# The masks of the delta rule's decays: GpSimd's additions in place of VectorE's maximum and minimum

## The diff under test

The two masks, constants of 128x128 that are 1e30 in size everywhere with one sign or the other, are clipped once at the start to 0 and 1e30 (`C_MSW`) and to 0 and -1e30 (`C_MT`). GpSimd then adds them to the differences, right behind the two subtractions in its phase -3. VectorE's maximum and minimum of phase -2 are gone, and ScalarE's exponentials wait for GpSimd.

```diff
@@ dve_consts
+        dve.e.tensor_scalar(out=cst[:, C_MSW:C_MSW + 128], in0=cst[:, C_MSW:C_MSW + 128], scalar1=0.0, scalar2=None,
+                            op0=ALU.max).then_inc(*up("dve_c", "msw"))
+        dve.e.tensor_scalar(out=cst[:, C_MT:C_MT + 128], in0=cst[:, C_MT:C_MT + 128], scalar1=0.0, scalar2=None,
+                            op0=ALU.min).then_inc(*up("dve_c", "mt"))
@@ act_d
         if f == -1:
-            act.wait_ge(*on("dve_d", "Em", t))
+            act.wait_ge(*on("pool_d", "Em", t))
             act.e.activation(out=EB[:], in_=EB[:], func=AF.Exp, scale=-1.0).then_inc(*up("act_d", "EB", t))
-            act.wait_ge(*on("dve_d", "D4", t))
+            act.wait_ge(*on("pool_d", "D4", t))
@@ dve_d
-        if f == -2:
-            dve.wait_ge(*on("pool_d", "E0", t))
-            dve.e.tensor_tensor(out=H4(EB[:]), in0=H4(EB[:]), in1=B4(cst[:, C_MSW:C_MSW + 128]), op=ALU.max).then_inc(
-                *up("dve_d", "Em", t))
-            dve.wait_ge(*on("pool_d", "D0", t))
-            dve.e.tensor_tensor(out=H4(D4[:]), in0=H4(D4[:]), in1=B4(cst[:, C_MT:C_MT + 128]), op=ALU.min).then_inc(
-                *up("dve_d", "D4", t))
-        elif f == 0:
+        if f == 0:
@@ pool_d, phase -3, behind the two subtractions
+            pool.wait_ge(*on("pool_d", "E0", t))
+            pool.e.tensor_tensor(out=H4(EB[:]), in0=H4(EB[:]), in1=B4(cst[:, C_MSW:C_MSW + 128]), op=ALU.add).then_inc(
+                *up("pool_d", "Em", t))
+            pool.wait_ge(*on("pool_d", "D0", t))
+            pool.e.tensor_tensor(out=H4(D4[:]), in0=H4(D4[:]), in1=B4(cst[:, C_MT:C_MT + 128]), op=ALU.add).then_inc(
+                *up("pool_d", "D4", t))
```

## The computation

```python
gc = jnp.cumsum(g, axis=-1)
incl = jnp.tril(jnp.ones((c, c), dtype=bool))
strict = jnp.tril(jnp.ones((c, c), dtype=bool), k=-1)
decay = jnp.exp(jnp.where(incl, gc[..., :, None] - gc[..., None, :], -jnp.inf))
kb = k * beta[..., None]
lower = jnp.where(strict, jnp.einsum('nbhid,nbhjd->nbhij', kb, k) * decay, 0.0)
a_mat = lower + jnp.eye(c, dtype=lower.dtype)
u = triangular_solve(a_mat, v * beta[..., None])
w = triangular_solve(a_mat, kb * jnp.exp(gc)[..., None])
qk = jnp.where(incl, jnp.einsum('nbhid,nbhjd->nbhij', q, k) * decay, 0.0)
```

## Where the time went without the edit

| | |
|---|---|
| median of 3 executions | 1697.63 us (1696.31 to 1788.1) |
| profiled execution | 1694.93 us, span of its slowest core 1693.4 us |
| spans of the 8 cores | 1667.0 to 1693.4 us |
| TensorE busy in matmuls | 1329.0 us (78%) |
| VectorE busy | 721.0 us (43%) |
| ScalarE busy | 525.0 us (31%) |
| GpSimd busy | 340.9 us (20%) |
| chain that ended last, by engine | TensorE 64%, DMA 10%, VectorE 9%, issue 6%, ScalarE 4%, GpSimd 1% |

### One profiled run, no edit

The page is one execution under the profiler, slowest core; times in us unless marked ns, Lnnn a source line. Parts: engine busy times, 40 slices in busy tenths (PEclk is TensorE's granted clock), DMA queues, the critical chain, the costliest instruction groups (busy, mean ns, idle before and its releaser), DMA issues.

```text
span 1693.4 us, 26990 instructions; the slowest of 8 cores (1667.0 to 1693.4 us)
## 1 busy us (share of the span) xinstructions
PE 1329.0 (78%) x9496; PEld 703.8 (42%) x9496; DVE 721.0 (43%) x1613; ACT 525.0 (31%) x1332; POOL 340.9 (20%) x511
## 2 busy tenths in 40 slices
PE   1288899946755687667988632999899999999997
PEld 1143455423433575453444510235444444444443
DVE  2523345312598744654702968027312222122237
ACT  3431234322466624312424944014211100111114
POOL 3010110132365434211000020030042510134100
PEclk9999899977865557758999965899899999999999
DMA  8510310024412155367300079850044520243204
GB/s 188 164 34 4 63 27 1 5 60 114 109 38 42 43 125 110 76 159 197 110 0 1 2 204 325 287 90 2 13 53 57 71 27 0 26 60 39 35 6 195
DMA packets 117378, 133.78 MB, mean 79 GB/s; under 512 B 25054, under 2 KB 93022, under 8 KB 117215
## 3 DMA queue, kind: packets, MB, share of 16 engines
q1 hardware_dynamic: 63679, 97.94, 19.1%
q0 software_dynamic: 53568, 34.12, 15.5%
HBM read 142.21 MB, written 16.43 MB: 94 GB/s over the span
## 4 chain that ended last, share of the span: by engine, by line
PE 64%; DMA 10%; DVE 9%; issue 6%; SPq 5%; ACT 4%; POOL 1%; DVEq 0%; POOLq 0%; ACTq 0%
PE ps L369 35%; PE ps L2281 10%; PE ps L370 5%; SPq L1378 4%; PE ps L2105 3%; DMA KV_as<-cmk 3%; DMA xin_b<-x_p 2%; PE ps L706 2%; PE ps L1591 1%; DMA ndel_s<-Sn_ds 1%; PE ps L1615 1%; DMA S_ds<-sdel 1%; DVE nxn_m L424 1%; DVE msm_at L1958 1%; DVE pbf_at L1986 1%
## 5 line engine op out<-in xcount | busy, mean ns | idle before, releaser
L2314 DVE TENSOR_TENSOR aT_f<-ps,sgf_f 128x512 bf16<-128x512 f32 (+1 forms) x110 | 62.7, 586 | 256.8 <-ACT sgf_f L2291 256.8
L2281 PE MATMUL ps<-wdn_f,aT_f 128*128 128x512 bf16 (+1 forms) x748 | 162.4, 379 | 3.0 <-DVE aT_f L2314 3.0
L2291 ACT ACTIVATE sgf_f<-ps 128x512 f32<-128x512 f32 (+1 forms) x110 | 54.2, 513 | 338.0 <-PE ps L370 337.9
L369 PE MATMUL ps<-h_f,wg_f 128*128 128x512 bf16 (+1 forms) x770 | 155.8, 339 | 1.8 <-DVE x_x L2323 0.9
L369 PE MATMUL ps<-h_f,wu_f 128*128 128x512 bf16 (+1 forms) x770 | 155.6, 339 | 0.0
L369 PE MATMUL ps<-hT_m,wsl_m 128*128 128x512 bf16 (+2 forms) x742 | 144.4, 332 | 4.2 <-DVE unews_b L655 4.2
L374 POOL DMA_DIRECT2D wg_f<-w_gate x96 | 51.0, 581 | 449.8 <-PE ps L370 322.0
L2281 PEld LDWEIGHTS ps<-wdn_f,aT_f 128*128 128x128 bf16 (+1 forms) x748 | 72.2, 97 | 92.3 <-issue 5.7
L441 PE MATMUL ps<-idb_m,nxn_m 128*128 128x128 bf16 (+1 forms) x424 | 39.2, 247 | 81.0 <-DVE nxn_m L424 57.4
L369 PEld LDWEIGHTS ps<-h_f,wg_f 128*128 128x128 bf16 x770 | 65.9, 98 | 75.9 <-issue 3.7
L369 PEld LDWEIGHTS ps<-h_f,wu_f 128*128 128x128 bf16 x770 | 66.1, 98 | 73.8 <-issue 2.0
(11 more groups left out here) (380 smaller groups left out, 2566.0 us busy)
## 6 DMA issues: line engine op xcount, KB each, us to landing
KV_as<-cmk SPq DMA_DIRECT2D x16, 1024.0 KB, 20.7
KV_as<-cmv SPq DMA_DIRECT2D x16, 1024.0 KB, 5.5
U_u<-upad_up SPq DMA_DIRECT2D x128, 65.8 KB, 2.0
xin_b<-x_p SPq DMA_DIRECT2D x16, 512.0 KB, 4.1
S_ds<-sdel SPq DMA_DIRECT2D x32, 256.0 KB, 3.8
xr_o<-x_p SPq DMA_DIRECT2D x16, 512.0 KB, 4.1
y_p<-x_x SPq DMA_DIRECT2D x16, 512.0 KB, 2.6
wsl_m<-w_in POOLq DMA_DIRECT2D x48, 128.0 KB, 8.6
```

Source lines behind the costliest of these rows:

```text
L369: pe.e.matmul(out, lhsT=lhs(kc), rhs=rhs(kc), start=(kc == 0), stop=False)
L2281: ins = pe.e.matmul(ps[r % 8][:n, :], lhsT=aT[:, k, t * 128:t * 128 + n], rhs=wdn[half][:, k, :], start=(k == 0), stop=(k == 10))
L2291: act.e.activation(out=sgf[q % 2][:, 0:n], in_=ps[(q % 4) * 2][:, 0:n], func=AF.Silu).then_inc(*up("act_f", "sg", q))
L2314: dve.e.tensor_tensor(out=aT[:, gi * 2 + cc, t0:t0 + n], in0=ps[(q % 4) * 2 + 1][:, 0:n], in1=sgf[q % 2][:, 0:n], op=ALU.mult).then_inc(*u ...
```

## On the chip

Run time stayed within half a per cent, up by 0.33%.

The changed kernel takes 1706.09 us, against 1699.62 us for the kernel before, both medians of 20 executions. The ratio is 1.0033, with a 95% interval of 1.0019 to 1.0047, so about 5.6 us more (0.0033 x 1699.6). It is not the quotient of the two medians, because all ratios here leave out executions in which one half of the chip ran at a lower clock.

A forecast was written before the change was run, and what follows sets the result against it. The prediction took a full VectorE to bound the kernel's layer norm stretch, 450 to 590 us. 7.6 us gained less 3.1 us given back made 4.5 us, so 1697.6 us became about 1693 us, range 1684 to 1701 us.

The forecast's parts named there:

- That VectorE bounds the layer norm's stretch: Between 450 and 590 us, layer norm beside the tiles: VectorE full, 44.03 of 50 us, against 28.02 for GpSimd.
- 7.6 us were counted: Seven tiles in the full stretch: about 15.2 us leave VectorE, half of it counted as gained, 7.6 us.
- half of the masks' time is path: In the full stretch the chain steps onto the mask now and then; half of 15.2 us was counted.
- I count a fifth of the 15.5 us, 3.1 us, given back: Fourteen additions, 1.105 us each, in seven tiles delay GpSimd's layer norm subtractions: 3.1 us of about 15.5 us lost.
- in the other nine tiles ... nothing: Tiles outside the full stretch: VectorE has room and masks arrive two steps ahead of use, so no effect.
- The way to the other side: Additions delay layer norm subtractions, engines slow each other on 4-byte data: all 15.5 us on path, 7.6 gained, 1705.5 us.

## Review

### Why the prediction was wrong

The prediction was 1693 us, 4.5 us faster, with a range of 1684 to 1701 us; the kernel came out at 1706.09 us, 5.6 us slower. About 2 us of the distance is the base: 1697.6 us from 3 executions, 1699.62 us from 20.

**The main cause.** GpSimd's additions cost about as much where VectorE is full as VectorE's masks are worth, and in the last five tiles they cost with little to win. Where VectorE is full they cost because they hold VectorE up: with additions that nobody waits for it was busy for 6.9 us more in the layer norm's stretch (95.3 against 88.4 us), without a new instruction. With VectorE's two instructions taken away and nothing in their place the kernel took about 10.5 us less (0.9938 of the time before); with two additions per tile put onto GpSimd that nobody waits for, and VectorE's masks kept, about 10.7 us more (1.0063). The two cancel in that stretch (from the first to the last of GpSimd's subtractions for the layer norm, mean of eight cores): 98.7 us before, 92.0 us without the masks, 104.6 us with the idle additions, 99.1 us in the changed kernel. With the masks moved for tiles 11 to 15 alone the kernel took 5.9 us more (1.0035), as much as the whole change; with those of tiles 0 to 10 alone, 0.9989 of the time before, with an interval of 0.9973 to 1.0004.

**What was right.** That VectorE bounds the layer norm's stretch, and about the size of the gain there: 7.6 us were counted (from 15.2 us for both masks; they took 7.6 and 6.9 us, 14.5 us), and the stretch became 6.7 us shorter (98.7 - 92.0) with the masks gone. That half of the masks' time is path was a guess that came out near.

**The step that failed: "I count a fifth of the 15.5 us, 3.1 us, given back".** The term had GpSimd's additions as time on GpSimd, of which only what delays the layer norm's subtractions reaches the path. In the same stretch they cost 5.9 us as idle additions (104.6 - 98.7) and 7.1 us from the kernel without masks to the changed one (99.1 - 92.0). Two things were mis-sized. The duration was taken from the difference, 1.105 us, but an addition of a repeated mask took 1.33 and 1.29 us there, 18.3 us for fourteen. And above all, the sum had no term for what VectorE loses: while GpSimd works through a row of instructions that read SBUF, VectorE instructions with two SBUF operands stand still. A squaring of the layer norm that takes 0.42 us undisturbed took 3.533 us before, held across GpSimd's two differences, and 6.011 us after, held across four instructions. Part of the 6.9 us by which the idle additions held VectorE fell on its masks, which the changed kernel does not have there. When five memsets per tile (2.6 us, nothing read) took the place of the idle additions, the stretch stayed at 98.8 us and the time at 1.0013. So GpSimd's lateness makes little of this cost; an estimate of 2 us remains, as VectorE was busy for 2.2 us less there than before (86.2 us) and the stretch was no shorter. In the changed kernel itself VectorE was busy for 83.3 us in the stretch, 5.1 us more than without masks (78.2 us); the other 2.0 of the 7.1 us were not tried by themselves. The profile before already showed the holding: the minimum itself took between 0.674 and 1.644 us, and the 1.091 us that the prediction used as its duration was in part this waiting:

```profile
L1231 DVE TENSOR_TENSOR D_d<-D_d,cst_m x16: 674/682/1644, 366.7 to 693.6; 128x512 f32<-128x512 f32 x16
```

**The second failure: "in the other nine tiles ... nothing".** The masks do arrive ahead of use in the late tiles, but GpSimd has other work behind them. The additions of tile 14 stand between the loads of the value weights, which GpSimd issues: eight loads over 10.3 us in place of 7.9 us, and TensorE's wait for the last of them went from 6.8 to 10.5 us (means of eight cores, one execution each). Those of tile 15 hold two small VectorE instructions of the decoding states, 1.116 us each in place of about 0.226 us, 1.8 us together, and TensorE waits for these too. What the loads cost of the kernel's time is not settled: with the masks of tile 14 alone back on VectorE the loads were issued over 7.8 us and the wait was 7.6 us, but the time was 1.0023 (1.0004 to 1.0041) against 1.0033, which does not separate 2.4 us from nothing.

**The way to the other side** that the prediction named, additions ahead of the subtractions and both engines slowing each other, is in part the one that came: VectorE is held, but with the memsets, which make the subtractions as late, the stretch stayed, and the squares that are held longest are of 2-byte data, not of the 4-byte data that it named. That its 1705.5 us lie near the 1706.09 us measured is luck: it put the whole price into the layer norm, where the change comes out even.

**What stays open.** Taking the masks away and adding idle additions give 0.2 us more together, the change 5.6 us; the intervals (about 4 us either way for each of the two runs, 2.4 us for the change) allow the difference. That masks come late to ScalarE does not explain it. In the changed kernel all of ScalarE's waits of over 0.2 us for a masked difference, on every core, lie in tiles 1 to 5: 6.3 us together on the mean of eight cores, 2.1 us before. With tiles 0 to 10 moved they are 8.4 us, and the time is 0.9989. With tiles 11 to 15 moved, where these tiles' masks are on VectorE, they are 7.4 us. The stretch in which TensorE works through the decoding states as they are loaded, from about 586 to 647 us, was not tried. It took 54.3 us before, 56.8 us after, 57.2 us with tiles 0 to 10 moved and 59.1 us with tiles 11 to 15 moved (means), and from 51.8 to 61.9 us from core to core, up to 60.9 us also without late additions; whether late additions lengthen it is not known.

### What to carry to other kernels

Work moved from a full VectorE to an idle GpSimd is not free of VectorE: price it as GpSimd's time plus what VectorE is held by, and look in the profile for VectorE instructions whose longest is many times their median while GpSimd runs a row of instructions. Ask for each tile what stands behind the new work in GpSimd's order, above all the loads that it issues. Here even the move for the tiles in which VectorE is full gained nothing clear of noise (0.9989), and elsewhere it cost.

### What the runs showed of the hardware

- VectorE was held across a whole row of GpSimd instructions, not one: 6.011 us for a 128x512 squaring that began while GpSimd issued two loads and ended after four arithmetic instructions. The Trainium skill (SBUF — State Buffer, section "Summary: rules for kernel authors") has the second one to issue blocked until the first finishes; in this trace it waited longer. In tile 15 an instruction of 64 elements per partition waited for one addition only (1.116 us). What decides between the two was not tried.
- An instruction of 4 elements per partition with a single SBUF operand can be caught as well: 5.766 us, where its shortest took 0.150 us. With memsets in place of additions it took 4.654 us, held across two differences and five memsets.
- GpSimd's memsets of the same total time left the layer norm's stretch at 98.8 us, the additions made it 104.6 us. The longest squaring was 3.110 us with the memsets and 6.011 us with the additions.
- An addition of a 128x128 f32 mask, repeated over four heads, to a 128x512 f32 tile took GpSimd 1.266 us (median), the subtraction of one value per head and partition 1.039 us, and VectorE's maximum with the same mask 0.682 us.
